# Second layer: the sample's queries, keys and values of each head pair in a chunk of their own, in fp32 from the unsplit weights

## The diff under test

The sample's tile leaves the Q and K chunks. A new chunk B is the first of every step: with 32 sample tokens as stationary (kept as plain fp32 in `smp_t`), it multiplies the unsplit fp32 weights in `raw`, and writes the four 32-row column tiles of one bank: rows 0 to 63 the keys of two heads, rows 64 to 127 the queries; beside them the rotary parts and the values. It has one norm and one turn (Z, two transposes). Chunks per pair: 10 instead of 11 (B, four Q, four K, K of the cache). The load of the next weights into `raw` waits until B has read it. In the lists, the splits W of the fill stand later, and the step's last K chunk stands earlier.

```diff
-CD = TT + LT
-CHUNKS = [(w, t) for t in range(LT) for w in "QK" if (w, t) != ("Q", TT)]
+CHUNKS = [("B", NT)] + [(w, t) for t in range(NT) for w in "QK"] + [("K", TT)]
+CD = len(CHUNKS)
...
-          ("S", 7), ("R", 7), ("N", 8), ("T", 6), ("K", 4), ("Y", 3), ("N", 9), ("W", 3), ("S", 8), ("R", 8),
-          ("T", 7), ("K", 5), ("X", 4), ("N", 10), ("T", 8), ("Y", 4), ("O", 2)]
...
+STEP_D = [chunk(0), ("P", TT), ("N", 0), chunk(1), ("S", 0), ("N", 1), ("R", 0), chunk(2), turn(0), ("S", 1),
+          ("N", 2), turn(1), ("R", 1), ("T", 0), chunk(3), ("S", 2), ("N", 3), ("W", 0), ("R", 2), ("O", 0),
+          ("T", 1), chunk(4), ("S", 3), turn(2), ("N", 4), ("R", 3), chunk(5), turn(3), chunk(6), ("T", 2),
+          ("S", 4), ("N", 5), ("W", 1), ("R", 4), ("T", 3), turn(4), ("S", 5), ("N", 6), ("R", 5), ("T", 4),
+          chunk(7), ("N", 7), turn(5), ("S", 6), ("W", 2), ("R", 6), ("O", 1), ("T", 5), turn(6), chunk(8),
+          ("S", 7), ("R", 7), ("N", 8), ("T", 6), chunk(9), turn(7), ("N", 9), ("W", 3), ("S", 8), ("R", 8),
+          ("T", 7), turn(8), ("T", 8), ("O", 2)]
...
-    if _j in (2, 4, 6, 8):
-        FILL_D.append(("W", (_j - 2) // 2))
+    if _j in (5, 7, 8, 9):
+        FILL_D.append(("W", (5, 7, 8, 9).index(_j)))
...
             def load_heads(m):
...
+                if m:
+                    sp.wait_ge(s_proj2, CD * (m - 1) + 1)
...
+            def sample_d(q, par):
+
+                b = chunk_bank(q, par, 0)
+                chunk_free(q, 0)
+                for k in range(KL):
+                    pe.wait_ge(s_raw[k], raw_count(G_D + q))
+                    w = raw[:, k * WD:(k + 1) * WD]
+                    for j, c0 in enumerate((WQ, WQ + NOPE + VD, 0, QK)):
+                        pe.matmul(b[j * SMP:(j + 1) * SMP, 0:P], smp_t[:, j // 2, k, :], w[:, c0:c0 + P],
+                                  start=(k == 0), stop=(k == KL - 1), skip_group_check=True)
+                for k in range(KL):
+                    w = raw[:, k * WD:(k + 1) * WD]
+                    ropes = w[:, 0:WQ].rearrange("p (h d) -> p h d", h=2)[:, :, NOPE:QK]
+                    for j, (m, mv) in enumerate(((1, ropes), (0, w[:, WQ + NOPE:WQ + NOPE + VD]),
+                                                 (0, w[:, WD - VD:WD]))):
+                        mm = pe.matmul(b[j * SMP:(j + 1) * SMP, P:2 * P], smp_t[:, m, k, :], mv,
+                                       start=(k == 0), stop=(k == KL - 1), skip_group_check=True)
+                mm.then_inc(s_proj2, 1)
...
+                if what == "B":
...
+                    nc.scalar.activation(sqd[:, 0:P], b[:, 0:P], ACT.Square, accum_out=ssq[:, c % 2, 0:1])
+                    for h in range(2):
+                        r = slice(P + h * ROPE, P + (h + 1) * ROPE)
+                        last = nc.scalar.activation(sqd[0:SMP, r], b[0:SMP, r], ACT.Square,
+                                                    accum_out=ssq[0:SMP, c % 2, 2 + h:3 + h])
+                    last.then_inc(s_act2, 1)
+                    return
```

More of the change, by code:

```diff
@@ L110, with chunk, turn @@
 UNIT_D = [None] + [(h, i) for h in range(2) for i in reversed(range(NT))]
-CD = TT + LT
-CHUNKS = [(w, t) for t in range(LT) for w in "QK" if (w, t) != ("Q", TT)]
+CHUNKS = [("B", NT)] + [(w, t) for t in range(NT) for w in "QK"] + [("K", TT)]
+CD = len(CHUNKS)
 CHUNK_D = {s: n for n, s in enumerate(CHUNKS)}
-TURN = {"Q": "X", "K": "Y"}
-STEP_D = [("Q", 0), ("P", 5), ("N", 0), ("K", 0), ("S", 0), ("N", 1), ("R", 0), ("Q", 1), ("X", 0), ("S", 1),
[6 rows of a table removed]
+TURN = {"B": "Z", "Q": "X", "K": "Y"}
+SQ, SK = NT + 1, NT + 1
+def chunk(n):
+    return CHUNKS[n]
+def turn(n):
+    return TURN[CHUNKS[n][0]], CHUNKS[n][1]
+STEP_D = [chunk(0), ("P", TT), ("N", 0), chunk(1), ("S", 0), ("N", 1), ("R", 0), chunk(2), turn(0), ("S", 1),
[5 more added lines that the diff above has]
+          ("T", 7), turn(8), ("T", 8), ("O", 2)]
 FILL_D = []
-for _j, _chunk in enumerate(CHUNKS):
-    FILL_D.append(_chunk)
+for _j in range(CD):
+    FILL_D.append(chunk(_j))
     if _j:
         FILL_D.append(("N", _j - 1))
-    if _j in (2, 4, 6, 8):
-        FILL_D.append(("W", (_j - 2) // 2))
+    if _j in (5, 7, 8, 9):
+        FILL_D.append(("W", (5, 7, 8, 9).index(_j)))
     if _j > 2:
-        FILL_D.append((TURN[CHUNKS[_j - 3][0]], CHUNKS[_j - 3][1]))
-FILL_D += [("N", CD - 1)] + [(TURN[CHUNKS[_j][0]], CHUNKS[_j][1]) for _j in (CD - 3, CD - 2)]
+        FILL_D.append(turn(_j - 3))
+FILL_D += [("N", CD - 1), turn(CD - 3), turn(CD - 2)]
 LAST_D = [("P", TT),
@@ L150, in gain_row @@
     return None
-AHEAD = {"C", "M", "G", "X", "Z", "Q", "K", "Y", "N"}
+AHEAD = {"C", "M", "G", "X", "Z", "Q", "K", "Y", "N", "B"}
 def order_d(p):
@@ L217, in build @@
         chunk_mask = keep("chunk_mask", [P, P], BF16)
+        o_gqk = at[0]
         g_qk = keep("g_qk", [P, 2, 2, HD])
+        smp_t = alias("smp_t", [P, 2, KL, SMP], o_gqk)[0]
         g_q = keep("g_q", [P, QK])
@@ L234, in build @@
         sq_pe = keep("sq_pe", [P, ROPE])
+        o_pe = at[0]
         pe_tmp = keep("pe_tmp", [P, 3, ROPE])
+        g_heads = alias("g_heads", [P, NOPE], o_pe)[0]
         ssq = keep("ssq", [P, 2, 4])
@@ L462, in chunk_bank @@
         def chunk_bank(q, par, c):
-            return (PRJ + TRB)[c % 4] if q == 0 else PRJ[(par + c) % 2]
+            return (PRJ + TRB)[c % 4] if q == 0 else PRJ[c % 2]
         def raw_count(g):
@@ L548, in load_late @@
                 elif g < G_OB + 2:
+                    if g == G_OB:
+                        sp.wait_ge(s_proj2, CD * (MP - 1) + 1)
                     load_cols(g, w_ob, (g - G_OB) * 512, 512)
@@ L1041, in _ @@
                         qa_turn(TT - 1)
-            pe.wait_ge(s_lat_hi, LT + TT)
+            pe.wait_ge(s_lat_hi, LT + TT - 2)
             pe.wait_ge(s_lat_lo, LT + TT)
             pe.wait_ge(s_kpet_e, LT)
-            pe.wait_ge(s_zeros_d, 2)
             def chunk_free(q, c):
@@ L1062, in query_d @@
                      [(whi, wlo)[m][slot][:, k * WD:k * WD + WQ] for m in range(2)]) for k in range(KL)],
-                    piece(q + G_D, KL) if c == 0 else None).then_inc(s_proj2, 1)
+                    piece(q + G_D, KL) if c == 1 else None).then_inc(s_proj2, 1)
             def keyval_d(q, par, t):
@@ L1073, in turn_qk @@
             def turn_qk(q, what, t):
-                c = CHUNK_D["Q" if what == "X" else "K", t]
+                c = CHUNK_D[{"Z": "B", "X": "Q", "Y": "K"}[what], t]
+                if what == "Z":
+                    pe.wait_ge(s_nrm2, SQ * q + 1)
+                    pe.wait_ge(s_dve2, CD * q + c + 1)
+                    if begun(CD * q + c):
+                        pe.wait_ge(s_xev2, CD * q + c)
+                    pe.transpose(XB[:, 0:P], qn2[:, 1, 0:P], ident[:, :])
+                    pe.transpose(XB[:, P:P + SMP], qn2[0:SMP, 1, P:2 * P], ident[0:SMP, 0:SMP]).then_inc(s_xp2, 1)
+                    return
                 if what == "X":
-                    pe.wait_ge(s_nrm2, TT * q + t + 1)
+                    pe.wait_ge(s_nrm2, SQ * q + t + 2)
                 else:
@@ L1127, in out_d @@
                     pe.wait_ge(s_act2, CD * (p + 1))
+                    pe.wait_ge(s_dve2, CD * p + 1)
                     for h in range(2):
@@ L1173, in step_d @@
                             continue
-                        if what == "Q":
+                        if what == "B":
+                            sample_d(p + 1, 1 - par)
+                        elif what == "Q":
                             query_d(p + 1, 1 - par, n)
@@ L1177, in step_d @@
                             keyval_d(p + 1, 1 - par, n)
-                        elif what in "XY":
+                        elif what in "XYZ":
                             turn_qk(p + 1, what, n)
@@ L1194, in _ @@
             step_d(-1, 1, att=False)
-            pe.wait_ge(s_zeros_d, 3)
+            pe.wait_ge(s_zeros_d, 1)
             pe.wait_ge(s_masks, 7)
@@ L1502, in lat_hi @@
                 act.wait_ge(s_latx, i + 1)
-                nc.scalar.activation(turned(latt[0], t, P), bank[4][:, :].rearrange("p (k c) -> p k c", k=KL),
-                                     ACT.Copy).then_inc(s_lat_hi, 1)
+                if t != NT:
+                    nc.scalar.activation(turned(latt[0], t, P), bank[4][:, :].rearrange("p (k c) -> p k c", k=KL),
+                                         ACT.Copy).then_inc(s_lat_hi, 1)
                 c0, n = [(t * P, P), (SEQ, SMP), (TOK, P)][max(0, t - NT + 1)]
@@ L1508, in qa_hi @@
             def qa_hi(t):
-                n = P if t < NT else SMP
+                n = P
                 act.wait_ge(s_latx, LT + t + 1)
@@ L1547, in _ @@
                 nc.scalar.activation(sigc[:, :], bank[2 + n % 2][:, 0:HALF], ACT.Sigmoid).then_inc(s_act_c, 1)
-                if n == 1:
-                    qa_hi(TT - 1)
                 if 1 < n < 2 + PIECES:
@@ L1562, in chunk_d @@
                     act.wait_ge(s_sum2, CD * q + c)
+                if what == "B":
```

(99 more changed lines are left out.)

## The computation

```python
def expand_kv(latent, w_kv_b, g_knope):
    kv = (latent @ w_kv_b).reshape(bsz, t_len, MLA_HEADS, MLA_NOPE + MLA_V)    # 8 heads, 128 + 128
    return rms_norm(kv[..., :MLA_NOPE], g_knope), kv[..., MLA_NOPE:]

def mla_query(h, w_in, g_qa, w_q_b, g_qn, g_qp, pos):
    proj = h @ w_in
    qa = rms_norm(proj[..., :Q_LORA], g_qa)                                    # 512 columns
    gate = proj[..., Q_LORA:]
    q = (qa @ w_q_b).reshape(bsz, t_len, MLA_HEADS, MLA_QK)                    # 8 heads, 128 + 64
    qn = rms_norm(q[..., :MLA_NOPE], g_qn)
    qp = rope(rms_norm(q[..., MLA_NOPE:], g_qp), pos)
    return jnp.concatenate([qn, qp], axis=-1), gate
...
# the sample's 32 tokens read the 128 cached tokens and themselves; the prompt is causal in chunks of 64
```

## Where the time went without the edit

| | before |
|---|---|
| median of 3 runs | 780.62 us (780.27 to 782.2) |
| profiled execution | 781.31 us, span 779.5 us |
| TensorE busy, share of the span | 740.3 us, 95% |
| VectorE | 435.1 us, 56% |
| ScalarE | 323.7 us, 42% |
| GpSimd | 117.6 us, 15% |
| chain that ended last | TensorE 84%, VectorE 6%, ScalarE 4%, issue 2% |
| granted TensorE clock, 500 to 740 us | 1.00 |

### Its profile

One profiled execution on the slowest core, in us unless ns is written; L12 is line 12 of the kernel. 1 busy time (PEld: TensorE's weight loads), 2 busy tenths in 40 slices (PEclk: granted clock), 3 DMA queues, 4 the chain that ended last, 5 costly groups with the idle time before them and its releaser, 6 DMA issues.

```text
span 779.5 us, 13646 instructions
## 1 busy us (share of the span) xinstructions
PE 740.3 (95%) x4769; PEld 610.8 (78%) x4769; DVE 435.1 (56%) x1068; ACT 323.7 (42%) x824; POOL 117.6 (15%) x184
## 2 busy tenths in 40 slices
PE   5999999999999999999997999999999999999996
PEld 4888888888888888678896799997766776765685
DVE  5638575757576767642346334166665665655433
ACT  7354444454444443424624324243343442444421
POOL 3212011111111111000112100422212112120011
PEclk9999999999999999999999999999999999999998
DMA  8441313222222222160342412211010011013303
GB/s 243 120 139 48 97 58 89 62 82 62 81 62 82 64 82 79 59 222 27 142 145 65 144 55 95 95 49 48 25 47 25 2 59 50 0 40 101 118 1 114
DMA packets 69722, 61.95 MB, mean 79 GB/s; under 512 B 7561, under 2 KB 56225, under 8 KB 69665
## 3 DMA queue, kind: packets, MB, share of 16 engines
q1 hardware_dynamic: 69664, 61.20, 24.9%
HBM read 51.02 MB, written 10.17 MB: 78 GB/s over the span
## 4 chain that ended last, share of the span: by engine, by line
PE 84%; DVE 6%; ACT 4%; issue 2%; POOL 1%; DMA 1%; SPq 0%; DVEq 0%; ACTq 0%; POOLq 0%
PE bank L492 16%; PE bank L494 15%; PE bank L493 15%; PE bank L793 3%; PE bank L827 3%; PE bank L803 3%; PE bank L837 2%; PE bank L1107 2%; PE bank L1135 2%; PE bank L839 2%; PE bank L838 2%; PE bank L1152 2%; PE bank L1154 2%; PE bank L1153 2%; PE bank L1105 2%
## 5 line engine op out<-in xcount | busy, mean ns | idle before, releaser
L492 PE MATMUL bank<-whi,hthi 128*128 128x384 f32 (+3 forms) x376 | 131.4, 350 | 7.6 <-DVE wlo L1898 6.8
L493 PE MATMUL bank<-wlo,hthi 128*128 128x384 f32 (+3 forms) x376 | 126.0, 335 | 0.0
L494 PE MATMUL bank<-whi,htlo 128*128 128x384 f32 (+3 forms) x376 | 125.9, 335 | 0.0
L492 PEld LDWEIGHTS bank<-whi,hthi 128*128 128x128 f32 x376 | 71.1, 189 | 15.4 <-issue 7.6
L492 PE MATMUL bank<-hthi,whi 128*128 128x272 f32 x256 | 75.2, 294 | 0.0
L494 PE MATMUL bank<-hthi,wlo 128*128 128x272 f32 x256 | 73.6, 287 | 0.0
L493 PE MATMUL bank<-htlo,whi 128*128 128x272 f32 x256 | 73.5, 287 | 0.0
L1898 DVE SCALAR_TENSOR_TENSOR wlo<-raw,g_col,whi 128x512 fp32r<-128x512 f32 (+2 forms) x104 | 69.1, 710 | 7.5 <-ACT whi L1270 7.5
L493 PEld LDWEIGHTS bank<-wlo,hthi 128*128 128x128 f32 x376 | 71.3, 190 | 1.6
L494 PEld LDWEIGHTS bank<-whi,htlo 128*128 128x128 f32 x376 | 71.0, 189 | 1.9
L1270 ACT ACTIVATE whi<-raw,g_col 128x512 fp32r<-128x512 f32 (+2 forms) x104 | 64.8, 687 | 15.6 <-PE bank L839 15.6
(11 more groups left out here) (220 smaller groups left out, 1534.2 us busy)
## 6 DMA issues: line engine op xcount, KB each, us to landing
raw<-in_w_in_a SPq DMA_DIRECT2D x64, 256.0 KB, 3.5
raw<-in_w_in_b SPq DMA_DIRECT2D x24, 256.0 KB, 3.1
raw<-in_w_o_a SPq DMA_DIRECT2D x16, 256.0 KB, 2.9
raw<-in_w_kv_b SPq DMA_DIRECT2D x16, 256.0 KB, 3.0
raw<-in_w_o_b SPq DMA_DIRECT2D x16, 256.0 KB, 3.4
raw<-in_w_q_b SPq DMA_DIRECT2D x16, 192.0 KB, 2.4
x_in<-in_x_prompt SPq DMA_DIRECT2D x4, 512.0 KB, 5.3
out<-qkn SPq DMA_DIRECT2D x8, 256.0 KB, 2.4
```

Source lines behind the costliest of these rows:

```text
L492: eng.matmul(dst, st[0], mv[0], start=(k == 0), stop=False)
L493: eng.matmul(dst, st[0], mv[1], start=False, stop=False)
L494: mm = eng.matmul(dst, st[1], mv[0], start=False, stop=(k == n - 1))
```

## Measured

The edit cost 0.78% of the run time.

| | before | changed |
|---|---|---|
| median, same chip | 780.93 us (780.27 to 782.2, 4 runs) | 787.11 us (785.88 to 787.85, 4 runs) |
| profiled execution, span | 781.31 us, 779.5 us | 785.88 us, 784.1 us |
| mean granted TensorE clock of the profiled execution | 0.995 | 0.985 |
| TensorE busy | 740.3 us | 736.7 us |
| first scores of the first step, of the last step | 543.7, 700.8 us | 541.4, 705.4 us |

The changed kernel is 0.8% slower: ratio 1.0078, 95% interval 1.0063 to 1.0093. Forecast were 770 us, with a range of 764.5 to 775.

The account below looks back on a forecast made before the run. TensorE was taken to bound the kernel, hardly waiting. Saved chunk work of 13.6 us, less 2.1 for waits at step ends and 1 in the fill, gave -10.5 us: 770 us, range 764.5 to 775.

Parts of the forecast that it names:

- The new chunk's own price: New chunk on TensorE, once per pair: 28 fp32 products in overlapping column tiles, about 0.9 + 0.9 us without its transposes.
- The saving: TensorE per pair: 5.4 us of chunks and turns removed, about 2.0 added; net 3.4 us, 13.6 over four pairs.
- The new turn: The new chunk's two transposes on TensorE, 0.2 us per pair.
- The waits in the fill: Next pair's weights load only after the new chunk reads the buffer, and the fill's last split comes later: 1 us more.
- the new wait at the end of a step: Last transpose of a step, only one turn covering its max, exponential and scaling: 0.7 us on each of three steps.
- The opposite case that had been named: New chunk's column tiles do not overlap: 5.6 us plus 0.2 against 5.4 removed, about 785 us; slower given 0.04.

Follow-up runs that it names:

- the output product covered by the key chunk: Changed kernel with units 7 and 8's scores, transposes and turns first, then last split, last key chunk, its norm, output product last: 778.72 us, ratio 0.9958.
- the splits moved: Kernel with covered output product, plus a step's second split behind unit 4's scaling and the fill's splits one place earlier: 772.72 us, ratio 0.9928 to the kernel before.
- TensorE in an order of its own: Kernel with covered output product and moved splits, but TensorE does the last key chunk between unit 7's and 8's transposes, other engines after unit 8's copies: 766.84 us.

## Looking back

### Why the prediction was wrong

The changed kernel took 787.11 us instead of 780.93 because it left the end of three steps uncovered. TensorE waited there for 3.2 to 3.3 us, where it had waited 0.5 to 0.6, for the softmax tile of unit 8, the step's last piece of attention, which stood behind a norm and a weight split in VectorE's order; and after that wait its clock was for most of the time granted at the lower level, 1.2 GHz, so that the output product behind it took 3.9 to 4.6 us instead of 2.2. Both together cost more than the new chunk saved.

- The new chunk's own price was forecast rightly. It was read from products of the same form, four column tiles at a time, at 1.8 us for 28 products, and measured 1.9 to 2.0. The Trainium skill, "TensorE: Matmul & The Clock Gate", section "Part 3: Packing small matmuls — row/col tiling", says that small products whose outputs lie in different groups of 32 partitions run at the same time; the trace agrees, with 32 records of 273 ns within 1.0 to 1.1 us.
- The saving was forecast nearly rightly, at 3.4 us per pair of heads and 13.6 in all. From the first scores of one step to those of the next, start to start, TensorE's query products fell from 10.9 to 8.9 us and the key/value products from 17.1 to 14.2, against 2.0 us for the new chunk and 0.4 for its turn; with about 0.5 us of turns less, that is 3.1 us in the first step and 3.2 in the second. The fill up to its first scores saved 3.8 and the third step 2.0, since the new chunk stands at the head of a step where a key/value chunk stood, and the last step has neither: 12.1 us over the four pairs. The new turn had been put at 0.2 us. The waits in the fill grew by 1.1 us, where 1 had been forecast.
- The term that failed is the new wait at the end of a step, put at 0.7 us on each of three steps. Measured were 3.2 to 3.3 us before the transpose and 0.5 more before the output product, 2.9 us per step over the 0.7 to 0.9 of the kernel before. The place was named, but it was sized from waits of up to 1.1 us that stand in the middle of a step, and only the max, the exponential and the scaling were counted. In VectorE's order the norm of the last key chunk and a weight split of 1.00 us stood ahead of that max, and the norm in turn waited for squares on ScalarE, sums, and a power on GpSimd: 3.6 us from the end of the key chunk's products to the max, then 1.3 to the transpose. The kernel before has the same order, but a key/value chunk of 2.75 us filled that time on TensorE, and the change moved this chunk to the chain's head. Putting unit 8's scores and scaling ahead of norm and split in the kernel before brought only 1.6 us (779.25 against 780.83); moving the key chunk in the kernel before as the change does, with nothing else, made it 791.67 against 780.97 us.
- A term was missing: the clock. After the wait the output product ran at a mean granted clock of 0.59, 0.60 and 0.50 in the three steps and took 3.93, 3.99 and 4.61 us, against 2.24 in the kernel before: 5.8 us in all. With seven products of no use put into the wait the kernel took 782.76 instead of 787.11 us, and two of the three output products took 2.40 us. The Trainium skill, the same page, section "HAM oscillation — how this bites in real kernels", tells of kernels whose waits let the clock fall to half so that the next stretch of work starts slow; the trace agrees, with a mean granted clock of 0.63 in the 4.4 us after the first step's wait and 1.00 in the 44 us up to its start.
- Added up over the kernel: -12.1 us for the chunks and their turns, +1.1 for the waits in the fill, +8.8 for the waits at the end of three steps, +5.8 for the output products. That is +3.6 of the 4.6 us by which the spans of the profiled executions differ; the last 1.0 us was not taken apart. The timed median differs by 6.2; the other three timed executions had a mean clock of 0.982 to 0.983, the profiled one 0.985, so the profiled one had lost the clock least.
- The opposite case that had been named, about 785 us because the column tiles do not overlap, comes near the measured time by chance: they overlap, at 2.0 us for the chunk instead of the 5.6 that this case would have needed. That the narrow products pull the clock down was tested too and is not so: the clock fell to 0.60 in a kernel without them, and stayed at 1.00 in a kernel with them and without the wait.

With TensorE's last key chunk between the transposes of units 7 and 8, unit 8's scores and scaling ahead of norm and split, and splits moved off short chains, the changed kernel takes 766.84 us (ratio 0.9808 to the kernel before). The kernel before, with unit 8's scores first and one split moved, takes 776.03 on the same chip. So the chunk is worth about 9.2 us of the 13.6 that had been worked out. Of the 4.4 us between, 1.5 are missing in the chunks' own times (12.1 us, in the changed kernel), and 1.2 are waits (from 500 to 735 us 6.1 us in the better kernel against 4.9 in the other, with all causes listed); the rest was not taken apart.

### What to carry to other kernels

When a change takes work out of a full engine, list what that work was covering: follow the dependent chain that ran beside it through every engine's own order, with the norms and splits that stand ahead in the queue, and put that whole length, not only the chain's own operations, against what cover is left. A wait on TensorE of the length seen here (2.2 us and more) is to be priced twice, for itself and for the work behind it at the lower clock. A good check before building is to move the cover away in the old kernel; here that alone showed 10.7 us.

### What the runs showed of the hardware

In the profiled executions waits of 2.2 to 3.3 us, each followed within a microsecond by one of 0.2 to 0.5, cost the clock at nine ends of a step out of nine: in the changed kernel, in the one with its last split moved away, and in the kernel before with its last key chunk moved. Waits that came to 1.6 to 2.3 us in two parts cost it at four ends out of twelve (unit 8's scores ahead of the last key chunk, the seven products put into the wait, and the two kernels with the output product covered by the key chunk), and the same kernel could go either way. With unit 8's scores ahead of the last key chunk there were waits of 0.7 and 1.0 to 1.1 us; the output product behind them took 2.39 us in one step and 4.08 and 4.00 in the other two of the same execution.

The times of a kernel show it as well. With waits of 1.2 and 0.4 to 0.7 us close together at the end of a step (the output product covered by the key chunk, and the splits moved), seven of twelve executions kept a mean clock of 0.994 to 0.996 (771.2 to 773.0 us) and five fell to 0.979 to 0.985 (778.0 to 782.3 us); with 0.4 and 0.2 us there in two steps, and none over 0.7 us in the third (TensorE in an order of its own), all five executions stayed at 0.995 to 0.996 and within 2.0 us. So a kernel with such waits has a spread that its best execution doesn't show.
